# A hybrid attention step on one core: scores and turned blocks in one ring of five PSUM banks, weights scaled block by block

**Trace summary.** How to read it: one execution, slowest core, us unless ns; L and a number is a source line. 1 busy time by engine, 2 the same in 40 slices (tenths; PEclk the granted TensorE clock), 3 DMA queues, 4 the chain that set the end, 5 groups by cost and what they waited for, 6 DMA issues and landing times. The chain is left out here.

```text
span 4070.9 us, 71442 instructions
## 1 busy us (share of the span) xinstructions
PE 3764.3 (92%) x25130; PEld 3173.2 (78%) x25130; DVE 2260.2 (56%) x4997; ACT 1524.7 (37%) x2640; POOL 919.5 (23%) x1026
## 2 busy tenths in 40 slices
PE   7997799599999999989988699999999999999998
PEld 6885687466666666666766599999999999999998
DVE  4444343455565656666776355645656564565555
ACT  2222121355555555454544332323233233323222
POOL 0003000121222212121211232342252234224221
PEclk9998899799999999999999799999999999999999
DMA  5785762677777768777874343344334333433332
GB/s 184 249 265 192 261 211 90 215 230 247 225 256 232 255 218 278 226 239 232 264 226 160 105 139 125 111 129 128 106 123 141 117 119 119 144 104 104 121 124 69
DMA packets 435264, 720.75 MB, mean 177 GB/s; under 512 B 31828, under 2 KB 271444, under 8 KB 433789
## 3 DMA queue, kind: packets, MB, share of 16 engines
q1 hardware_dynamic: 366666, 481.66, 36.9%
q0 software_dynamic: 47488, 218.01, 15.9%
q10 hardware_dynamic: 20787, 16.92, 1.5%
HBM read 648.83 MB, written 134.48 MB: 192 GB/s over the span
## 5 line engine op out<-in xcount | busy, mean ns | idle before, releaser
L1431 POOL TENSOR_TENSOR d_up_lo<-d_up_raw,d_up_hi 128x512 fp32r<-128x512 f32 x400 | 530.5, 1358 | 1232.7 <-ACT d_up_hi L1587 1232.7
L1464 PE MATMUL d_ups<-d_a_hi,d_up_hi 128*128 128x416 f32 x1600 | 579.6, 362 | 18.6 <-DVE d_a_lo L1738 9.0
L730 POOL DMA_DIRECT2D c_v<-in_v_cache x512 | 285.7, 558 | 1293.0 <-issue 1292.5
L1466 PE MATMUL d_ups<-d_a_hi,d_up_lo 128*128 128x416 f32 x1600 | 568.4, 355 | 0.0
L1465 PE MATMUL d_ups<-d_a_lo,d_up_hi 128*128 128x416 f32 x1600 | 563.7, 352 | 0.0
L1780 DVE TENSOR_TENSOR d_y<-d_y,d_dps 128x416 f32<-128x416 f32 x640 | 366.1, 585 | 212.5 <-PE d_dps L1466 212.5
L1464 PE MATMUL d_dps<-d_u_hi,d_down_hi 128*128 128x416 f32 x1280 | 451.9, 353 | 9.7 <-DVE d_y L1780 9.3
L1466 PE MATMUL d_dps<-d_u_hi,d_down_lo 128*128 128x416 f32 x1280 | 451.6, 353 | 0.0
L1465 PE MATMUL d_dps<-d_u_lo,d_down_hi 128*128 128x416 f32 x1280 | 447.0, 349 | 0.0
L960 ACT COPY b_wT<-bc_turn 128x512 f32<-128x512 f32 (+1 forms) x480 | 234.5, 523 | 544.4 <-PE bc_turn L769 536.3
L756 PE MATMUL b_s<-b_k,b_q 64*128 64x512 f32 (+3 forms) x1920 | 288.0, 405 | 69.9 <-DMA c_map_of<-in_map_of 36.5
(11 more groups left out here) (175 smaller groups left out, 5799.4 us busy)
## 6 DMA issues: line engine op xcount, KB each, us to landing
c_v<-in_v_cache POOLq DMA_DIRECT2D x512, 256.0 KB, 4.3
c_k<-in_k_cache SPq DMA_DIRECT2D x512, 256.0 KB, 3.7
d_down_raw<-in_w_down SPq DMA_DIRECT2D x80, 1024.0 KB, 5.1
d_up_raw<-in_w_up SPq DMA_DIRECT2D x80, 1024.0 KB, 7.6
out_ka_win<-in_ka_state POOLq DMA_DIRECT2D x8, 4064.0 KB, 16.9
out_va_win<-in_va_state POOLq DMA_DIRECT2D x8, 4064.0 KB, 28.6
d_up_raw<-in_w_out SPq DMA_DIRECT2D x20, 1024.0 KB, 7.5
a_x<-in_x_prompt SPq DMA_DIRECT2D x32, 512.0 KB, 6.6
```

What stands on the lines that cost most here:

```text
L1431: last = nc.gpsimd.tensor_tensor(up_lo[n % 2][:, c:c + 2, :], up_raw[n % 2][:, c:c + 2, :], up_hi[n % 2][:, c:c + 2, :].bitcast(F32), ALU. ...
L1464: nc.tensor.matmul(dst, w_hi, x_hi, start=first, stop=False)
L1466: return nc.tensor.matmul(dst, w_lo, x_hi, start=False, stop=last)
```

**Starting point.**

- median of 3 runs: 4077.03 us
- the profiled execution, its span: 4072.82 us, 4070.9 us
- TensorE busy, weight loads: 3764.3 us (92%), 3173.2 us
- VectorE, ScalarE, GpSimd busy: 2260.2 us (56%), 1524.7 us (37%), 919.5 us (23%)
- `project`, until TensorE's last matmul of it: about 712 us
- `attend`: first score, end of the last product: 748.3 us, about 2266 us
- mean granted TensorE clock: 0.968

**Computes.**

```python
qa, ka, va, qb, kb, vb = project_qkv(rmsnorm(x, norm_attn), w_in, pos)   # x: (2048, 1024), w_in: (1024, 3072)
# dilated heads: three causal windows (128,1), (512,4), (2048,16), merged by their softmax denominators
oa = combine_branches([dilated_branch(qa, ka, va, w, d) for w, d in BRANCHES])
# differential heads: two softmax maps per head over all earlier keys
a  = softmax(where(valid, q @ k.T * 64 ** -0.5, -inf))
ob = head_norm((a[0] - lam * a[1]) @ v)
h  = x + concat([oa, ob]) @ w_out
y  = rmsnorm(h + relu(rmsnorm(h) @ w_up) ** 2 @ w_down)
```

**Change tried.** Scores lose their own two banks: the ring has five (TR = 5), and a score takes two uses of it. Weights are scaled for one row `(n, b)` at a time, in the slot before that row is turned. TensorE's order within a slot is turn, ticks, score, product instead of turn, ticks, product, score. `chunk_values` of a chunk moves from its tick 3 to tick 0 of the next chunk, in front of that chunk's scores. Keys number 5 are copied by ACT instead of DVE. TensorE no longer waits for the decode constants at the start (the waits stand at their first uses), and the two mask loads have a semaphore each. A buffer less is used for the window's scores. The scores stay six matmuls on 64 rows each.

```diff
-    WS, KR, QR, CB, TR, OR = 4, 5, 4, 4, 3, 4
+    WS, KR, QR, CB, TR, OR = 4, 5, 4, 4, 5, 4
-    BY_VECTOR = (3, 5, 7)
+    BY_VECTOR = (3, 7)
...
-        s_ps = [ps(f"b_s{mm}") for mm in range(2)]
         turn = [ps(f"bc_turn{i}") for i in range(TR)]
...
+            if at_slot(s + LAG):
+                for mm in range(2):
+                    turn_no["score", *row[s + LAG], mm] = len(turn_no)
...
                 def score(n, b):
...
-                    if e:
-                        for mm in range(2):
-                            pe.wait_ge(s_used[mm], e)
+                    us = [turn_no["score", n, b, mm] for mm in range(2)]
+                    for u in us:
+                        if u >= TR:
+                            was_copied(pe, u - TR)
...
                 def turn_weights(n, b, mm):
                     u = turn_no[n, b, mm]
-                    if b == 0 and mm == 0:
-                        pe.wait_ge(w_ready, n + 1)
+                    if mm == 0:
+                        pe.wait_ge(w_ready, block0[n] + b + 1)
...
+                def values_and_scores(g, i):
+                    if i == 0 and 0 < g <= NG:
+                        chunk_values(g - 1)
+                    if i == 0 and 0 <= g < NG:
+                        chunk_scores(g)
...
-                        if i == 3:
-                            chunk_values(g)
-
-                pe.wait_ge(const_in, 16 * 5)
+
                 for s in slots:
                     for g, i in ticks_of[s][0:1]:
-                        if i == 0 and 0 <= g < NG:
-                            chunk_scores(g)
+                        values_and_scores(g, i)
...
+                    if at_slot(s + LAG):
+                        score(*row[s + LAG])
                     if at_slot(s - 1):
                         product(*row[s - 1])
-                    if at_slot(s + LAG):
-                        score(*row[s + LAG])
...
-                def scale_weights(n, mm):
-                    cols = (tile_of(n) + 1) * P
-                    rows, share = w[n % WR], inv[:, n % WR, mm:mm + 1]
-                    dve.wait_ge(exp_done, 2 * n + mm + 1)
...
+                def scale_weights(n, b):
+                    cols, rows = slice(b * 512, b * 512 + wide(n, b)), w[n % WR]
+                    share = inv[:, n % WR, :]
+                    if b == 0:
+                        dve.wait_ge(exp_done, 2 * n + 2)
+                        link(nc.vector.reciprocal(share, total[:, n % WR, :]))
+                        if diff(n):
+                            link(nc.vector.tensor_scalar(share[:, 1:2], share[:, 1:2], keep["neg_lam"][:, 0:1], None, ALU.mult))
+                    first = nc.vector.tensor_scalar(rows[0][:, cols], rows[0][:, cols], share[:, 0:1], None, ALU.mult)
+                    if diff(n):
+                        link(first)
+                        nc.vector.scalar_tensor_tensor(out=rows[0][:, cols], in0=rows[1][:, cols], scalar=share[:, 1:2],
+                                                       in1=rows[0][:, cols], op0=ALU.mult, op1=ALU.add).then_inc(w_ready, 1)
+                    else:
+                        nc.vector.tensor_scalar(rows[1][:, cols], rows[1][:, cols], share[:, 1:2], None,
+                                                ALU.mult).then_inc(w_ready, 1)
...
                 for s in slots:
                     if at_slot(s - 1 + LAG):
                         n, b = row[s - 1 + LAG]
                         take_scores(n, b)
                         if b == blocks(n) - 1:
                             find_shift(n)
+                    if at_slot(s + 1):
+                        scale_weights(*row[s + 1])
                     for g, i in ticks_of[s]:
                         tick(g, i)
-                    for n in range(STEPS):
-                        if first_exp(n) + 1 == s:
-                            scale_weights(n, 0)
-                        if second_exp(n) + 1 == s:
-                            scale_weights(n, 1)
```

More of the change, by code:

```diff
@@ L489, in attend @@
         comb = sb("c_comb", [P, 3 * NP, TD])
-        s_ps = [ps(f"b_s{mm}") for mm in range(2)]
         turn = [ps(f"bc_turn{i}") for i in range(TR)]
         o_ps, co_ps, cs_ps = ps("b_ops"), ps("c_ops"), ps("c_s")
-        bias_in, lam_in = sem("b_bias_in"), sem("b_lam_in")
+        bias_in, lam_in = [sem(f"b_bias_in{i}") for i in range(2)], sem("b_lam_in")
         lam_summed, lam_exped = sem("b_lam_summed"), sem("b_lam_exped")
@@ L499, in attend @@
         v_in = [sem(f"b_v_in{i}") for i in range(KR)]
-        s_full = [sem(f"b_s_full{mm}") for mm in range(2)]
-        s_used = [sem(f"b_s_used{mm}") for mm in range(2)]
         shift_ready, exp_done, w_ready = sem("b_shift_ready"), sem("b_exp_done"), sem("b_w_ready")
@@ L608, in was_copied, with was_scored @@
             eng.wait_ge(copied[u % TR], u // TR + 1)
+        def was_scored(eng, n, b):
+            for mm in range(2):
+                was_turned(eng, turn_no["score", n, b, mm])
         def x_bank(n, use):
@@ L626, in load_q @@
                     if n >= QR:
-                        for mm in range(2):
-                            sp.wait_ge(s_full[mm], block0[n - QR + 1])
+                        was_scored(sp, n - QR, blocks(n - QR) - 1)
                     src = io["qT"][pair_of(n)].rearrange("l p s -> p l s")[:, :, tile_of(n) * P:(tile_of(n) + 1) * P]
@@ L634, in load_k @@
                     if c >= KR:
-                        for mm in range(2):
-                            sp.wait_ge(s_full[mm], block0[last_of(c - KR)] + (c - KR) % CB + 1)
+                        was_scored(sp, last_of(c - KR), (c - KR) % CB)
                     src = io["kT"][pair].rearrange("l p s -> p l s")[:, :, b * 512:(b + 1) * 512]
@@ L987, in chunk_weights @@
                     nc.scalar.activation(alpha[:, j:j + 1], old, ACT.Exp, bias=c_shift[:, j:j + 1], scale=SCALE)
[L988 removed]
+                    src = cs_ps[:, 0:2 * P] if kind(g) else prob[:]
                     nc.scalar.activation(prob[:], src, ACT.Exp, bias=c_shift[:, j:j + 1], scale=SCALE,
@@ L1047, in take_scores @@
                 def take_scores(n, b):
-                    e, cols = block0[n] + b, wide(n, b)
+                    cols = wide(n, b)
                     if b == 0 and n >= WR:
@@ L1057, in take_scores @@
                     for mm in range(2):
-                        dve.wait_ge(s_full[mm], e + 1)
+                        u = turn_no["score", n, b, mm]
+                        was_turned(dve, u)
                         dve.sem_inc(vec_gate, 1)
                         nc.vector.tensor_tensor_reduce(
-                            out=w[n % WR][mm][:, b * 512:b * 512 + cols], in0=s_ps[mm][:, 0:cols],
+                            out=w[n % WR][mm][:, b * 512:b * 512 + cols], in0=turn[u % TR][:, 0:cols],
                             in1=bias[diff(n)][:, at:at + cols], scale=1.0, scalar=-BIG, op0=ALU.add, op1=ALU.max,
-                            accum_out=part[:, n % WR, mm, b:b + 1]).then_inc(s_used[mm], 1)
+                            accum_out=part[:, n % WR, mm, b:b + 1]).then_inc(copied[u % TR], 1)
                 def find_shift(n):
                     for mm in range(2):
-                        dve.wait_ge(s_used[mm], block0[n + 1])
+                        was_copied(dve, turn_no["score", n, blocks(n) - 1, mm])
                     src = part[:, n % WR, :, 0]
@@ L1072, in find_shift @@
                     nc.vector.tensor_scalar(shift[:, n % WR, :], src, -SCALE, None, ALU.mult).then_inc(shift_ready, 1)
-                def scale_weights(n, mm):
-                    cols = (tile_of(n) + 1) * P
-                    rows, share = w[n % WR], inv[:, n % WR, mm:mm + 1]
-                    dve.wait_ge(exp_done, 2 * n + mm + 1)
-                    link(nc.vector.reciprocal(share, total[:, n % WR, mm:mm + 1]))
-                    if diff(n) and mm:
-                        link(nc.vector.tensor_scalar(share, share, keep["neg_lam"][:, 0:1], None, ALU.mult))
-                        nc.vector.scalar_tensor_tensor(out=rows[0][:, 0:cols], in0=rows[1][:, 0:cols], scalar=share,
-                                                       in1=rows[0][:, 0:cols], op0=ALU.mult,
-                                                       op1=ALU.add).then_inc(w_ready, 1)
-                        return
-                    scaled = nc.vector.tensor_scalar(rows[mm][:, 0:cols], rows[mm][:, 0:cols], share, None, ALU.mult)
-                    if mm:
-                        scaled.then_inc(w_ready, 1)
-                    elif diff(n):
-                        link(scaled)
+                def scale_weights(n, b):
[14 more added lines that the diff above has]
+                                                ALU.mult).then_inc(w_ready, 1)
                 def copy_keys(g, e):
@@ L1197, in row_shares @@
                 def row_shares(n):
+                    if n == 0:
```

(2 more changed lines are left out.)

38 lines of the change are left out of this document (18 added, 20 removed).

**Estimate beforehand.** TensorE was taken to bound the kernel, so only its idle time and lost clock could be won. The terms sum to -62.6 us against an execution of 4072.8 us, giving 4010 us (chance 0.57), range 3950 to 4060 us.

**After the run.** Change in run time: -2.3%.

The changed kernel takes 3980.93 us (median of 4 runs, 3976.3 to 3985.53), the kernel before beside it 4077.59 us (4 runs, 4073.64 to 4078.49): 0.9765 of the time, 95% interval 0.9748 to 0.9782, so 96.7 us less. The forecast was 4010 us, 63 us less than the execution it was made from.

The account below looks back on a forecast made before the run.

Parts of the forecast that it names:

- The constants: Start: without TensorE's wait for decode constants, first turned weights come at 753.1 instead of 768.7 us, -15.6 us.
- One ring of five: Dilated half: each of 28 key waits for ScalarE's copy shrinks by 0.5 us, -14 us; differential half 0.
- Scaling block by block: Halves and last tile: shorter waits for scaled weights, -17 us; scores waiting less for VectorE, -12 us.
- Scores ahead of the product: TensorE's slot order: the product gains a score's 0.9 us before needing its copies and bank, -3 us.
- the rival on VectorE's pace: Differential half: each block's turn waits for its own scaling and fold, making the kernel slower, 4140 us; chance 0.07.
- Keys 5: Dilated half: 72 more key copies on ScalarE lengthen waits where it is already late, +4 us.
- The value product: Decode value product, a tick later: had no wait and gets none, 0 us.
- Decode probabilities behind VectorE's scaling: Dilated half: VectorE's ticks and the decode exponential stand behind scaling, so TensorE's waits for it grow, +8 us.
- The clock: TensorE's granted clock: some of the 39 us lost returns if the longest waits go, -13 us.
- near 70: Sign of being right: TensorE's idle time in the two halves near 70 instead of 113 us.
- below 1.5 us each: Sign of being right: TensorE's waits for scaling stay below 1.5 us each.
- the waits move: Rival: ScalarE's bursts stay, waits move and the halves gain little, 4049 us; chance 0.18.

Follow-up runs that it names:

- e4_const_wait: The changed kernel with TensorE waiting for the five decode constants at the start again: 3989.24 us, 0.9783 of the kernel before.
- e5_banks_apart: The changed kernel with scores in two banks of their own and a ring of three again: 4021.59 us, 0.9872 of the kernel before.
- e3_whole_rows: The changed kernel with whole rows scaled again, behind the ticks as before: 4019.4 us, 0.9855 of the kernel before.
- e2_product_first: The changed kernel with the product ahead of the score again, ring and block scaling kept: 4011.61 us, 0.9835 of the kernel before.
- b1_score_first: The kernel before the change with only the score put ahead of the product: 4072.05 us, 0.9986 of the kernel before.
- c_values3_spread: The changed kernel with the value product back in tick 3 and a tile's two exponentials never in one slot: 3967.0 us, 0.973 of the kernel before.
- f1_keys5: The kernel of c_values3_spread with keys number 5 copied by VectorE again: 3961.82 us, 0.9716 of the kernel before.

**Why the prediction came out as it did.**

Direction, range and most signs were right; the size was 63 us for 97. The place of nearly every term was right and two sizes were far off, the ring's and the order's, by up to 27 and 28 us; that the result still lies inside the range is owed in part to the range's width. By the prediction's own steps:

- **The constants, -15.6.** The place was right (751.7 us for 753.1), the price was not: with the wait back the start is 13.1 us longer, but the median only 8.3 us and `attend` of the profiled execution only 1.9 us (e4_const_wait). In these executions the dilated half gave 8.7 us back, 4.8 of them by the clock behind the first turned weights, which varies between kernels that start at nearly the same moment. The term took a moment of the span for a gain in time. The rest of the start's 19.0 us belongs to other parts (4.1 us to the ring).
- **One ring of five, -14.** The mechanism (the keys' wait stands one bank further on, at the score) was right: that wait went from 31.2 to 22.4 us. The term was mis-sized all the same: 40.7 us by the medians without the ring in e5_banks_apart, 33 by the profiled executions. Three things were missed: some 10 us in the keys' busy time; that the faster rest would lift the old wait from 31.2 to 37.5 us; and the differential half, put at 0, where separate banks cost 6.3 us.
- **Scaling block by block, -17 and -12.** Right in kind and nearly in size, -29 against 38.5 (e3_whole_rows, with the place of the scaling taken back too). By the waits the shares were otherwise: TensorE's waits for scaling in the halves and the last tile fell by some 12 us for 17 (from 23.1 + 4.0 + 7.4 to 17.5 + 3.4 + 1.8), the scores' waits for VectorE by 21 for 12 (23.1 to 2.2). The last tile's first turn waits 2.81 us for 3.97, 1.16 less, where 1.1 was worked out. What it adds was right too: VectorE's scaling and folding rose from 237.7 to 320.4 us (the groups by line from 712 to 2270 us, 151.2 + 86.5 us before and 142.7 + 107.3 + 70.4 after), 82.7 for a forecast 84. That is a sum of durations; VectorE's busy time from the first turned weights to the last product did not grow by the forecast 14 us (949.8 us before, 948.1 after), because instructions overlap: a fold of 0.75 us from 2171.28 us has the next instruction starting at 2171.95. The 60 ns per instruction worked out from the Trainium skill's page "VectorE: DVE Perf Modes", section "The TRN2 errata", would have made 23. The prediction left out that the same section calls this formula too low for a single instruction and gives about 150 cycles as measured, estimated from that page 156 ns and 60 us. The trace's 219 ns hold for the durations.
- **Scores ahead of the product, -3.** The step that failed most: 30.7 us in the rest of the change (e2_product_first). I called the order "the old cycle turned by one place" and costed only the product. But the change also put the scaling of the next row behind the taking of a score in the same slot, so the turn now hangs on the score, and a product of about 1 us in front of the score lengthens that chain. I had this chain in the rival on VectorE's pace, and not the order that relieves it. In the kernel before, the order gives some 5.5 us (b1_score_first).
- **Keys 5, +4.** 4.3 measured, within the intervals. **The value product, 0**: about 5 us lost, within the intervals; why its slot costs more than tick 3's is not shown.
- **Decode probabilities behind VectorE's scaling, +8.** Too much: their wait in the dilated half is 5.5 us against 5.2.
- **The clock, -13.** Right in the differential half, 0.98 for 0.96, 0.02 x 658 = 13 us. In the dilated half it is 0.98 for 0.99, some 7 us the other way; 6.3 us at the low level stand in its first 20 us.

The single worths (8.3, 40.7, 38.5 and 30.7, less 4.3 and 5.2) sum to 109 us, more than the 97; a wait that two parts shorten would be counted with each. Of the signs named, idle time in the halves and the last tile is 66 us for "near 70", no keys wait for `b_wT` and the scores do; only the scaling waits "below 1.5 us each" were wrong (up to 1.9, and 2.8 in the last tile). Of the rivals, "the waits move" was right about 22.4 us and wrong about the time. VectorE did not set the pace: 17 fold waits in 160 blocks.

**What to carry to other kernels.**

When two parts of a change share a chain between engines, price the chain and not the parts: here the order of two TensorE steps was worth some 5.5 us in the kernel before and 30 us in the changed one, where the scaling hangs on the score. A bank that one kind of work holds idle can be worth more than the waits listed for the other kind, as part of a wait can hide in modelled busy time; compare the busy time of the same instruction count. When an engine starts earlier, look at the clock granted behind the start before counting the gain. And before a sum of stage lengths is set against a difference of medians, see whether the two profiled executions differ by as much.

**What was not expected of the hardware.**

The clock behind the start is not fixed by when the work begins. In the 10 us behind the first turned weights it was granted at 0.50 in the changed kernel (from 751.7 us), 0.85 in c_values3_spread (from 751.1 us) and 1.00 in f1_keys5 (from 751.1 us), with TensorE busy throughout them. In the 10 us ahead, TensorE was busy for 6.3, 5.5 and 5.7 us at 0.67, 0.81 and 0.93. That is up to 5 us for starts half a microsecond apart; each is one profiled execution, and what decides it is open. The clock goes with the differences between runs of one kernel too: the changed kernel's four runs took 3976.30, 3978.46, 3983.39 and 3985.53 us at mean granted clocks of 0.976, 0.975, 0.973 and 0.972. So it can be part of the differences of 4 to 9 us above.
